# Deferring a final layernorm into the next group's gate build, with two residual buffers and three expert buffers in place of four

### What does this kernel compute?

```python
def _peer(x, wq, keys, u, v):
    q = (x @ wq).reshape(B, S, PEER_HEADS, 2, PEER_HALF)
    sc = jnp.einsum('bshpc,hpnc->bshpn', q, keys)
    s_top, i_top = lax.top_k(sc, PEER_TOPK)
    ...
    ids = ia * N_KEYS + ib
    g = jax.nn.softmax(c_s, axis=-1)
    ...
        act = jax.nn.gelu(jnp.einsum('thkd,td->thk', u[idc], xc), approximate=False)
        return jnp.einsum('thk,thkd->td', gc * act, v[idc])

x1 = _layernorm(ALPHA * x + mix, ln1_g, ln1_b)
return _layernorm(ALPHA * x1 + _peer(x1, ...), ln2_g, ln2_b)
```

### What does the change do?

`final` now only adds the residual of both tiles, each into a buffer of its own (`ybr[0]`, `ybr[1]`). The normalisation and the store are recorded as a list and replayed two operations at a time after each step of the next group's `gd_build`; after the last group they run at once. A second residual buffer takes 4 KB of each partition; `UT` and `VB` go from four buffers each to three, which frees 4 KB of each partition.

```diff
+class Rec:
+    def __init__(self, S):
+        self.S = S
+        self.ops = []
+    def __getattr__(self, name):
+        f = getattr(self.S, name)
+        def wrap(*a, **k):
+            self.ops.append(lambda: f(*a, **k))
+        return wrap
...
-    UT = [sb(p4, "UT%d" % i, [128, 1024], BF16) for i in range(4)]
-    VB = [sb(p4, "VB%d" % i, [128, 1024], BF16) for i in range(4)]
+    UT = [sb(p4, "UT%d" % i, [128, 1024], BF16) for i in range(3)]
+    VB = [sb(p4, "VB%d" % i, [128, 1024], BF16) for i in range(3)]
...
-    yb = sb(p4, "yb4", [128, 1024], F32)
+    ybr = [sb(p4, "yb4_%d" % i, [128, 1024], F32) for i in range(2)]
...
-    def gd_build(g):
+    def gd_build(g, pend):
         qi = 0
+        pi = [0]
+        def pop(n):
+            for _ in range(n):
+                if pi[0] < len(pend):
+                    pend[pi[0]]()
+                    pi[0] += 1
...
                 S.cp("act", Gd[:, c0:c0 + 16, :], pA[:].rearrange("p (t a) -> p t a", a=128), [t_pA], [t_Gd])
+                pop(2)
+        pop(len(pend))
...
-            S.dma("sp", UT[r4][:], u_v[:, a, :], (), [t_UT[r4]])
-            S.dma("sp", VB[r4][:], v_v[:, a, :], (), [t_VB[r4]])
             r3 = a % 3
+            S.dma("sp", UT[r3][:], u_v[:, a, :], (), [t_UT[r3]])
+            S.dma("sp", VB[r3][:], v_v[:, a, :], (), [t_VB[r3]])
...
     def final(g):
         gb = g % 2
+        th = []
         for tl in range(2):
             ti = g * 2 + tl
-            S.stt("dve", yb[:], x1r[gb][:, tl, :], ALPHA, pA[:, tl * 1024:(tl + 1) * 1024], ALU.mult, ALU.add,
-                  [t_x1r[gb], t_pA], [t_yb])
-            layer_norm(S, yb, t_yb, st, t_st, junk, t_junk, lng, lnb, t_ln)
-            S.dma("sp", out_d[ti * 128:(ti + 1) * 128, :], yb[:], [t_yb], ())
+            S.stt("dve", ybr[tl][:], x1r[gb][:, tl, :], ALPHA, pA[:, tl * 1024:(tl + 1) * 1024], ALU.mult, ALU.add,
+                  [t_x1r[gb], t_pA], [t_ybr[tl]])
+        for tl in range(2):
+            ti = g * 2 + tl
+            rec = Rec(S)
+            layer_norm(rec, ybr[tl], t_ybr[tl], st, t_st, junk, t_junk, lng, lnb, t_ln)
+            th.extend(rec.ops)
+            th.append(lambda tl=tl, ti=ti: S.dma("sp", out_d[ti * 128:(ti + 1) * 128, :], ybr[tl][:], [t_ybr[tl]], ()))
+        return th
...
+    pend = []
     for g in range(NG):
-        gd_build(g)
+        gd_build(g, pend)
         o1, l1 = build_sel(g + 1) if g + 1 < NG else ([], [])
         dense(g, o1, l1)
-        final(g)
+        pend = final(g)
+    for f in pend:
+        f()
```

More of the change, by code:

```diff
@@ L743, in peer_phase @@
     Boh = [sb(p4, "Boh%d" % i, [128, 16, 128], BF16) for i in range(2)]
-    UT = [sb(p4, "UT%d" % i, [128, 1024], BF16) for i in range(4)]
-    VB = [sb(p4, "VB%d" % i, [128, 1024], BF16) for i in range(4)]
+    UT = [sb(p4, "UT%d" % i, [128, 1024], BF16) for i in range(3)]
+    VB = [sb(p4, "VB%d" % i, [128, 1024], BF16) for i in range(3)]
     HG = [sb(p4, "HG%d" % i, [128, TG], BF16) for i in range(4)]
     WW = [sb(p4, "WW%d" % i, [128, TG], BF16) for i in range(4)]
-    yb = sb(p4, "yb4", [128, 1024], F32)
+    ybr = [sb(p4, "yb4_%d" % i, [128, 1024], F32) for i in range(2)]
     junk = sb(p4, "junk4", [128, 1024], F32)
     st = sb(p4, "st4", [128, 8], F32)
-    (t_Gd, t_big, t_SC2, t_M1, t_IDX, t_CS, t_CI, t_II, t_sm, t_yb, t_junk, t_st) = trks(12)
+    (t_Gd, t_big, t_SC2, t_M1, t_IDX, t_CS, t_CI, t_II, t_sm, t_junk, t_st) = trks(11)
+    t_ybr = trks(2)
     t_SELr = trks(2)
@@ L873, in stage_h @@
             r4 = a % 4
-            S.dma("sp", UT[r4][:], u_v[:, a, :], (), [t_UT[r4]])
-            S.dma("sp", VB[r4][:], v_v[:, a, :], (), [t_VB[r4]])
             r3 = a % 3
+            S.dma("sp", UT[r3][:], u_v[:, a, :], (), [t_UT[r3]])
+            S.dma("sp", VB[r3][:], v_v[:, a, :], (), [t_VB[r3]])
             hp = hbank[r3][:, 0:TG]
             for k in range(8):
-                S.mm(hp, UT[r4][:, k * 128:(k + 1) * 128], xtb[:, k, :], k == 0, k == 7,
-                     [t_UT[r4], t_xtb], [t_pBh[r3]])
+                S.mm(hp, UT[r3][:, k * 128:(k + 1) * 128], xtb[:, k, :], k == 0, k == 7,
+                     [t_UT[r3], t_xtb], [t_pBh[r3]])
             S.actf(HG[r4][:], hp, AF.Gelu, [t_pBh[r3]], [t_HG[r4]])
@@ L885, in stage_o @@
             r4 = a % 4
+            r3 = a % 3
             for tl in range(2):
@@ L888, in stage_o @@
                     S.mm(pA[:, (tl * 2 + hf) * 512:(tl * 2 + hf + 1) * 512], WW[r4][:, tl * 128:(tl + 1) * 128],
-                         VB[r4][:, hf * 512:(hf + 1) * 512], a == 0, a == 127, [t_WW[r4], t_VB[r4]], [t_pA],
+                         VB[r3][:, hf * 512:(hf + 1) * 512], a == 0, a == 127, [t_WW[r4], t_VB[r3]], [t_pA],
                          sig=(tl == 1 and hf == 1))
```

### Where does the old version spend its time?

The page is one execution under the profiler, slowest core; times in us unless marked ns, Lnnn a source line. Parts: engine busy times, 40 slices in busy tenths (PEclk is TensorE's granted clock), DMA queues, the critical chain, the costliest instruction groups (busy, mean ns, idle before and its releaser), DMA issues.

```text
span 12518.9 us, 144902 instructions; the slowest of 8 cores (12449.6 to 12518.9 us)
## 1 busy us (share of the span) xinstructions
PE 7549.4 (60%) x42024; PEld 4242.3 (34%) x42024; DVE 5191.6 (41%) x8762; ACT 2401.7 (19%) x3715; POOL 4170.4 (33%) x2897
## 2 busy tenths in 40 slices
PE   2233445444677861856856757757757757658657
PEld 1112223221222221433433434434434434434334
DVE  3442232242121216454554544544544544544540
ACT  2332122121111110111111111111111111211111
POOL 2331110100222211344344444444444444443443
PEclk7666667667786765867767767768777777777668
DMA  3111121113222110634535535435435436436436
GB/s 48 32 32 29 22 30 21 22 31 73 67 51 61 42 61 12 189 114 142 177 112 157 168 110 167 153 113 180 145 115 185 138 113 186 136 114 193 125 116 203
DMA packets 712140, 1309.57 MB, mean 105 GB/s; under 512 B 126545, under 2 KB 157265, under 8 KB 707665
## 3 DMA queue, kind: packets, MB, share of 16 engines
q1 hardware_dynamic: 635234, 1186.26, 30.7%
q0 software_dynamic: 76144, 114.04, 6.1%
HBM read 1363.72 MB, written 117.44 MB: 118 GB/s over the span
## 4 chain that ended last, share of the span: by engine, by line
PE 25%; DMA 12%; DVE 11%; POOL 8%; issue 4%; SPq 1%; ACT 1%; DVEq 0%; POOLq 0%; ACTq 0%
PE ps_p4A L166 12%; DMA sb_UT<-u_s 11%; PE ps_p4B L166 7%; DVE sb_ABoh L179 6%; PE ps_p4C L166 6%; POOL sb_Boh L179 5%; POOL sb_yb L179 2%; SPq L108 1%; DVE sb_BIG L179 1%; POOL sb_junk L179 0%; PE ps_p4C L169 0%; DVE sb_yb L183 0%; DMA sb_x1r<-x_s 0%; DMA out<-sb_yb 0%; DVE sb_BIG L194 0%
## 5 line engine op out<-in xcount | busy, mean ns | idle before, releaser
L179 POOL TENSOR_TENSOR sb_WW<-sb_HG,sb_Gd 128x256 bf16<-128x256 bf16 x2048 | 1881.2, 921 | 3236.5 <-ACT sb_HG L173 3057.9
L166 PE MATMUL ps_p4A<-sb_VB,sb_WW 128*128 128x512 bf16 x8192 | 2417.1, 424 | 9.6 <-POOL sb_WW L179 9.2
L166 PE MATMUL ps_p4B<-sb_x1Tr,sb_UT 128*128 128x256 bf16 x11008 | 1635.2, 299 | 250.6 <-DMA sb_UT<-u_s 232.0
L166 PE MATMUL ps_p4A<-sb_ABoh,sb_Boh 128*128 128x128 bf16 x4096 | 477.4, 309 | 1974.6 <-POOL sb_Boh L179 1486.9
L179 DVE TENSOR_TENSOR sb_ABoh<-sb_iota_f,sb_SELT 128x4096 bf16<-128x4096 f32 x256 | 1252.8, 4925 | 488.3 <-PE ps_p4A L166 488.3
L166 PEld LDWEIGHTS ps_p4B<-sb_x1Tr,sb_UT 128*128 128x128 bf16 x11008 | 1117.7, 106 | 961.6 <-issue 761.7
L179 POOL TENSOR_TENSOR sb_Boh<-sb_ABoh,sb_SELT 128x2048 bf16<-128x2048 bf16 x192 | 1006.3, 5260 | 1085.7 <-DVE sb_ABoh L179 1085.7
L166 PEld LDWEIGHTS ps_p4A<-sb_VB,sb_WW 128*128 128x128 bf16 x8192 | 869.0, 106 | 705.6 <-issue 511.1
L166 PEld LDWEIGHTS ps_p4A<-sb_ABoh,sb_Boh 128*128 128x128 bf16 x4096 | 416.5, 143 | 2035.4 <-issue 2035.4
L173 ACT ACTIVATE sb_HG<-ps_p4B 128x256 bf16<-128x256 f32 x1376 | 527.3, 384 | 2750.8 <-PE ps_p4B L166 2720.7
L166 PE MATMUL ps_p4C<-sb_x1Tr,sb_UT 128*128 128x256 bf16 x5376 | 794.9, 298 | 128.4 <-DMA sb_UT<-u_s 118.7
(11 more groups left out here) (170 smaller groups left out, 9230.1 us busy)
## 6 DMA issues: line engine op xcount, KB each, us to landing
sb_UT<-u_s SPq DMA_DIRECT2D x2048, 256.0 KB, 3.8
sb_VB<-v_s SPq DMA_DIRECT2D x2048, 256.0 KB, 3.6
u_s<-u_l POOLq DMA_DIRECT2D x32, 1024.0 KB, 9.1
v_s<-peer_v POOLq DMA_DIRECT2D x32, 1024.0 KB, 9.5
sb_brT<-br_s SPq DMA_DIRECT2D x8, 2048.0 KB, 18.7
sb_xres<-x SPq DMA_DIRECT2D x32, 512.0 KB, 9.2
x_s<-sb_yb SPq DMA_DIRECT2D x32, 512.0 KB, 5.9
sb_x1r<-x_s SPq DMA_DIRECT2D x32, 512.0 KB, 5.4
```

The costliest lines, as they stand in the source:

```text
L166: self.emit("pe", lambda e: e.matmul(out, lhsT, rhs, start=start, stop=stop), reads, writes, sig)
L179: self.emit(eng, lambda e: e.tensor_tensor(out, in0, in1, op), reads, writes)
```

### How long did it take before?

| what | us |
|---|---|
| time, median of 3 runs (12414.17 to 12472.74) | 12421.52 |
| time of the profiled execution | 12520.49 |
| span of its slowest core (cores from 12449.6 to 12518.9) | 12518.9 |
| TensorE matmul busy | 7549.4 (60%) |
| VectorE busy | 5191.6 (41%) |
| GpSimd busy | 4170.4 (33%) |
| ScalarE busy | 2401.7 (19%) |
| share of the last chain in `UT` loads | 11% |

### What was expected?

The prediction took the dense loop to be bound by its loads in SyncE's in-order queue. 12421 us plus 1790 us of loop loss minus 130 us of deferral gain made 14080, rounded to 14100 us, range 13600 to 14700.

### What happened to the run time?

The edit cost 10.1% of the run time.

| | before | after |
|---|---|---|
| time, median of 10 runs each, us | 12429.26 (12268.28 to 12597.1) | 13671.99 (13543.53 to 13750.0) |
| ratio, 95% interval | | 1.101 (1.0915 to 1.1104) |
| span of the profiled execution, us | 12518.9 | 13682.9 |

A forecast was written before the change was run, and what follows sets the result against it.

The forecast's parts named there:

- mechanism: Dense loop, SyncE's queue: with three buffers one 6.8 us hop carries two iterations, 3.4 us each, against 2.35 us before.
- the transfer: Dense loop: slower loading shortens a load on the chain to about 4.2 us, between one hop's 4.48 and the median 3.8.
- the forecast's own sum: Whole kernel: 12421 us, plus 1790 us lost in 16 dense loops, minus 130 us gained by deferral, makes 14080 us.
- The matmuls of a hop: Dense loop, TensorE: the matmuls take 1.92 us of each hop, as read from one hop before the change.
- the selection work on TensorE: Dense loop: this work fits into the new gaps on TensorE, so nothing was added for it.
- the deferral: Between dense loop and end of gate build: 24 us leave, 16 come back in the build; gain 8 us a group, 130 in all.
- The low end of the range: Whole kernel: 13600 us, with dense-loop transfers near 3.5 us.
- counter-case: Transfers at 2.5 us, hop 5.1 us, loop 324 us, full 24 us a group kept: about 12040 us; chance of faster 0.03.

### Why was the forecast right, and which term was mis-sized?

The forecast was 14100 us with a range of 13600 to 14700; 13672 us was measured. Its mechanism held. Its loss was too large: +1680 us forecast, +1243 us measured. That the time lies in the range is in part luck, as shown below.

**Main cause: one `VB` buffer fewer.** The dense loop has 128 iterations. `stage_h(a)` loads and multiplies one `u` block, and `stage_o(a)`, two iterations later, multiplies with the `v` block of the ring `VB`. SyncE issues the loads in turn, `VB` of iteration a and then `UT` of iteration a+1. With three buffers the `VB` load is released only when `stage_o(a-3)` is done, at the end of iteration a-1. The `UT` load stands behind it and is needed at the start of iteration a+1, with only iteration a in between. The forecast said that a chain of release, load and matmuls would then carry two iterations in place of three. The trace shows this chain, 5.55 us for two iterations, against 7.0 us for three; after the change the last dense loop walks it 62 times, which is 124 of its 128 iterations (before, 30 times three iterations, 90 of 128). Cutting only `VB` to three in the kernel before made it slow as a whole (13691 us in two executions, against 12422 us for the kernel before beside them). Cutting only `UT` did nothing (12384 us). Issuing each `UT` load one iteration earlier, in the changed kernel with its three buffers, took the loss away (12445 us). So it is neither memory nor traffic but a load held in the queue behind another load's release. The granted clock is no cause either: on core 0 it was 1.00 in the last loop before and 0.98 after, and this loop took 291.2 and 376.7 us.

**The mis-sized term: the transfer.** The forecast took 4.2 us from issue to landing, between a hop of 4.48 us and the median of 3.8 us, and so 3.4 us an iteration and 435 us for a dense loop. Measured were 399.1 us (3.12 us an iteration) for the loop of the second to last group and 381.0 us (2.98 us) for the last one, which has no selection work in it. The transfers that stand on the chain of the last loop took 4.36 us on average before (30 of them) and 3.25 us after (62), so 4.2 us was almost the old value: the forecast had seen that lighter traffic shortens a load, but gave it 0.16 us of the 1.1 us.

**Two errors that met.** Put into the forecast's own sum, 3.25 us give a hop of 5.8 us, an iteration of 2.9 us, a loop of 372 us and 13070 us in all, below the stated range. Terms that erred the other way brought the time back in. The matmuls of a hop took 2.1 us on average in the last loop, not the 1.92 us of the one hop that was read. The forecast said that the selection work on TensorE would fit into the new gaps, but only a part did: loops with it took 398.0 us on average, 17 us more than the last one (27 us before). And the deferral gained some 26 us, not 130. The low end of the range was mis-worked too: transfers of 3.5 us, which it names, give 13330 us by the same sum; 13600 us takes 3.8 us.

The forecast's counter-case had every transfer at the minimum of 2.5 us and the loop at 324 us, as fast as before. The shortest of the 62 on the chain took 2.77 us and the average 3.25 us, and a loop 381 us or more.

The windows of the last dense loop, before and after; us, then busy time and count of TensorE's matmuls and weight loads, VectorE, ScalarE and GpSimd, then granted clock, DMA share and GB/s. The first pair is of the slowest cores (3 and 2), the second of core 0 in both:

```profile
12190.20:12484.00 293.80, 258.14 (x1525) 150.69 (x1522) 0.03 (x1) 50.23 (x130) 105.02 (x128) 0.90 0.74 222
```

```profile
13272.40:13653.40 381.00, 246.10 (x1494) 143.20 (x1521) 0.00 (x0) 50.10 (x129) 104.95 (x128) 0.98 0.55 173
```

```profile
12134.60:12425.80 291.20, 236.49 (x1527) 142.69 (x1525) 0.01 (x1) 50.43 (x129) 105.06 (x128) 1.00 0.74 224
```

```profile
13217.90:13594.60 376.70, 248.59 (x1527) 144.02 (x1525) 0.00 (x1) 50.48 (x130) 105.08 (x128) 0.98 0.56 175
```

The DMA engines were busy 0.55 of the time in place of 0.74, and each load landed sooner, which gives part of the loss back. That the lighter traffic is the reason fits all runs, but no run varied the traffic alone. The Trainium skill, in "DMA: Bandwidth & Descriptors", section "Latency and other measured facts", says that a lighter HBM load makes the fixed part of a transfer smaller. The trace agrees in direction (a median of 3.9 us at 222 GB/s and of 3.2 us at 173 GB/s for the `u` loads of this loop), though it can't tell that part from a wait between transfers.

**The deferral.** The forecast was a gain of 8 us a group: 24 us leave the gap between the dense loop and the next gate build, and 16 come back in the build. The gap shrank as forecast, from 26.8 to 2.3 us, but the build grew by 22.9 us, from 130.0 to 152.9; what is left is 1.7 us in that group and 1.4 us on average, some 20 us for 15 groups. The deferral alone, with four buffers in each ring, took 12437 us, a ratio of 1.002 (0.9949 to 1.009). So the change had almost nothing to win, and the second residual buffer was paid for by the buffer that mattered.

Why the build gave it all back is shown in part. From the first residual add to the end of the build VectorE was busy 117.2 us in place of 98.5 us: its 16 one-hots took 91.5 us against 78.5 and its 4 scalings 15.8 against 9.2, since they take turns with work on GpSimd. VectorE also stood 17.8 us for the square root, which ScalarE runs only after its copy of the gates (2.1 us before). Against that, its waits for the matmuls of the build fell from 30.6 to 5.7 us, and a wait of 7.8 us for a store went. Putting the reciprocal one step later gained 4.2 us a group and left 11.4 us of the wait for the square root; moving GpSimd's deferred work to VectorE gained some 4 us. Each cause is real and small in these forms; how the 22.9 us divide between them stays open.

**The sum.** All 16 loops together grew by 1250 us, the 15 stretches from residual add to end of build gained some 20 us, and the last normalisation, which nothing hides, gained 5 us (34.9 to 29.5 us). That makes 1224 us, by which the 16 groups grew in the profiled executions.

### What carries over to other kernels?

Before a ring of buffers is cut, count for every load how many iterations lie between the release of its buffer and its first use, and take from that what stands ahead of it in the same queue: the load that the trace names as late may be held by another ring. Where a queue issues two streams in turn, issue each load in the order in which the buffers come free, which here was worth as much as the buffers (12445 us against 12437 us with rings of four). Putting the two streams on two queues was not tried. When a term is the length of a wait in one hop, read it over all hops of a loop first: here one hop gave the matmuls 1.92 us where the average after the change was 2.1 us, and the transfers, which the forecast left near their old length, had an average of 3.25 us in place of 4.36. Work moved beside other work gains only if it does not lengthen the chain there. VectorE was busy only 87.3 of the 130.0 us of the build, and yet 22.9 of the 24.5 us moved there came back, because its deferred work and GpSimd's stood in line with the work of the chain.

### What did the runs show of the hardware that was not expected?

- VectorE and GpSimd took strict turns on operations that read two operands in SBUF. A 4.42 us one-hot on VectorE took 7.82 us when it started during a GpSimd operation, and a 1.89 us square on GpSimd 6.07 us when it started during that one-hot; each ended its own time after the other was done, within 0.2 us. Reductions on VectorE, with one such operand, did not wait: one took its usual 1.22 us (at 13201.84) during a GpSimd scaling (from 13201.64) that took 3.60 us, also its time alone. The Trainium skill, in "SBUF — State Buffer", section "SBUF: two separate sides", calls the port pair that the two share an exclusive lock, held for a whole instruction, also for VectorE operations with two SBUF inputs. The trace agrees, with these numbers.
- The granted TensorE clock differed between cores of one execution. In the last dense loop before it was 1.00 on core 0 and 0.90 on core 3 (TensorE busy 236.5 of 291.2 us and 258.1 of 293.8 us), and over all 16 loops these two cores lie 142 us apart. So 0.98 after against 0.90 before, as the slowest cores show it, is no effect of the change. In the gate build it was 0.50, the lower level of 1.2 GHz, in both kernels, with TensorE busy 31.9 of 155.2 us after.
- The median time of a 256 KB `u` load, issue to landing, was 3.8 to 4.0 us in the four kernels with loops of 2.3 to 2.5 us an iteration, and 3.0 to 3.1 us in the four with loops of 3.0 to 3.1 us; the minimum was 2.5 to 2.7 us in all of them.
